# Hybrid decoder trunk: FFN input units taken in pairs, gate and up, on alternating PSUM banks

### What is the reference?

```
def swiglu(h, w_i, w_o):
    gt, up = jnp.split(h @ w_i, 2, axis=-1)
    return (jax.nn.silu(gt) * up) @ w_o
...
    mod = (c @ w_ada[l] + b_ada[l])                       # 9 blocks of 1024 per layer
    h = ada_norm(x, norm_gain[l, 0], mod shift, mod scale)
    x = x + 0.5 * mod gate * swiglu(h, w_ffn_in[l, 0], w_ffn_out[l, 0])
    (the mixer)
    h = ada_norm(x, ...)
    x = x + 0.5 * mod gate * swiglu(h, w_ffn_in[l, 1], w_ffn_out[l, 1])
```

### What was edited?

On TensorE, units from `first` on are taken two at a time: all four waits of the pair stand ahead, and a new helper `mm3_pair` issues, for each kt, the six matmuls of both units, gate and up in turn, so that each matmul goes to the other bank than the one before it. The last matmul of each unit increments `unit_done`. `ada_group` for both units stands behind the pair. On ScalarE and VectorE the splits inside the paired part move from n + 3 to n + 4 (`SLOTS`): ScalarE splits behind SiLU, VectorE behind the `hid` multiply of the odd unit, where n is the odd unit and it splits n - 1 + 4 and n + 4. At k = `first` one more split of n + 3 closes the seam, and the output stage leaves out its split at k = 0.

```diff
--- before.py
+++ after.py
@@ -465,6 +465,15 @@
             nc.tensor.matmul(out, a, rl, start=False, stop=False)
             return nc.tensor.matmul(out, b, rh, start=False, stop=stop)
 
+        def mm3_pair(outs, slots, col, rh, rl, start, stop):
+
+            for out, s in zip(outs, slots):
+                nc.tensor.matmul(out, whi[:, s, col:col + P], rh, start=start, stop=False)
+            for out, s in zip(outs, slots):
+                nc.tensor.matmul(out, whi[:, s, col:col + P], rl, start=False, stop=False)
+            return [nc.tensor.matmul(out, wlo[:, s, col:col + P], rh, start=False, stop=stop)
+                    for out, s in zip(outs, slots)]
+
         def st_in_count(i):
 
             return 16 * (i // 2 + 1 + (1 if i >= 4 else 0))
@@ -667,7 +676,7 @@
                 if f == 1:
                     wait(pe, "tail_evac", L)
                     wait(pe, "ada_turned", 0, ADA_BLOCKS.index((L, 7)))
-                for k in range(U_IN):
+                for k in range(first):
                     n = unit(L, si, k)
                     unit_ready(pe, n)
                     b = (k + 3 * f) % 4
@@ -678,25 +687,37 @@
                     elif f == 0 and L:
                         group_done(pe, L - 1, "out1", 4 + (b + 1) % 4)
                     for kt in range(KT):
-                        if k < first:
-                            if k == 0:
-                                ul, ub = u_of(L, 2 * f)
-                                wait(pe, "u_lo", ul, ub * KT + U_LAST[kt])
-                            last = mm3(BK[b][:, 0:UW], n % SLOTS, kt * P, uH[:, kt], uL[:, kt], kt == 0, kt == KT - 1)
-                            if k == 0 and kt == 5:
-                                if f == 1:
-                                    add_squares(L, 2, KT - 2)
-                                add_squares(L, 2 * f, KT - 1)
-                            if k == 1 and kt == 4:
-                                spread_root(L, 2 * f)
-                            continue
+                        if k == 0:
+                            ul, ub = u_of(L, 2 * f)
+                            wait(pe, "u_lo", ul, ub * KT + U_LAST[kt])
+                        last = mm3(BK[b][:, 0:UW], n % SLOTS, kt * P, uH[:, kt], uL[:, kt], kt == 0, kt == KT - 1)
+                        if k == 0 and kt == 5:
+                            if f == 1:
+                                add_squares(L, 2, KT - 2)
+                            add_squares(L, 2 * f, KT - 1)
+                        if k == 1 and kt == 4:
+                            spread_root(L, 2 * f)
+                    last.then_inc(unit_done, 1)
+                for k in range(first, U_IN, 2):
+                    n = unit(L, si, k)
+                    for e in range(2):
+                        unit_ready(pe, n + e)
+                        if k + e >= 4:
+                            group_done(pe, L, si, k + e - 4)
+                        elif L:
+                            group_done(pe, L - 1, "out1", 4 + (k + e + 1) % 4)
+                    for kt in range(KT):
                         if (L, f, k) == (0, 0, 0):
                             pe.wait_ge(set_dve, 2 + KT + 1 + kt + 1)
                         elif k == first and kt % 2 == 0:
                             wait(pe, "h_lo", L, f * 8 + kt // 2)
-                        last = mm3(BK[b][:, 0:NT], n % SLOTS, kt * P, hH[:, kt], hL[:, kt], kt == 0, kt == KT - 1)
-                    last.then_inc(unit_done, 1)
+                        last = mm3_pair([in_bank(f, k + e)[:, 0:NT] for e in range(2)],
+                                        [(n + e) % SLOTS for e in range(2)], kt * P, hH[:, kt], hL[:, kt],
+                                        kt == 0, kt == KT - 1)
+                    for m in last:
+                        m.then_inc(unit_done, 1)
                     ada_group(L, si, k)
+                    ada_group(L, si, k + 1)
                 for k in range(U_OUT):
                     n = unit(L, so, k)
                     t, part = k // 3, k % 3
@@ -1309,11 +1330,13 @@
                             wait(act, "hid_f", e, p_)
                             a(hidH[:, p_], hid[:, p_ % 2, 0:NT], ACT.Copy).then_inc(S["hid_hi"], 1)
                     elif k % 2 == 0:
+                        if k == first:
+                            split_hi(act, n + LOOK)
                         unit_used(act, n)
                         a(sil[:, pair % 2, 0:NT], in_bank(f, k)[:, 0:NT], ACT.Silu).then_inc(evac["A"], 1)
-                        split_hi(act, n + LOOK)
+                        split_hi(act, n + SLOTS)
                     else:
-                        split_hi(act, n + LOOK)
+                        split_hi(act, n + SLOTS)
                         if (L, f, k) == (0, 0, 13):
                             small_act()
                         group_done(act, L, si, k)
@@ -1322,7 +1345,8 @@
                 load_sqrt(L)
                 l, sub = (L, 1) if f == 0 else (L + 1, 0)
                 for k in range(U_OUT):
-                    split_hi(act, unit(L, so, k) + LOOK)
+                    if k:
+                        split_hi(act, unit(L, so, k) + LOOK)
                     if k % 3 == 0 and k:
                         square(L, (2 * f + 1) * KT + k // 3 - 1)
                         if final:
@@ -1772,7 +1796,8 @@
 
                 for k in range(U_IN):
                     n, pair = unit(L, si, k), k // 2
-                    split_lo(dve, n + LOOK)
+                    if k <= first:
+                        split_lo(dve, n + LOOK)
                     ps = in_bank(f, k)
                     if k < first:
                         if k == 0:
@@ -1805,6 +1830,8 @@
                         unit_used(dve, n)
                         group_done(dve, L, si, k - 1)
                         tt(hid[:, pair % 2, 0:NT], sil[:, pair % 2, 0:NT], ps[:, 0:NT], ALU.mult).then_inc(evac["V"], 1)
+                        split_lo(dve, n - 1 + SLOTS)
+                        split_lo(dve, n + SLOTS)
                         low_hidden(pair)
                     if (L, f, k) == (0, 0, 12):
                         small_start()
```

### What did one profiled run look like?

The page is one execution under the profiler, slowest core; times in us unless marked ns, Lnnn a source line. Parts: engine busy times, 40 slices in busy tenths (PEclk is TensorE's granted clock), DMA queues, the critical chain, the costliest instruction groups (busy, mean ns, idle before and its releaser), DMA issues.

```text
span 1476.6 us, 33211 instructions
## 1 busy us (share of the span) xinstructions
PE 1440.7 (98%) x14126; PEld 1373.2 (93%) x14126; DVE 948.2 (64%) x1572; ACT 754.0 (51%) x1145; POOL 140.8 (10%) x155
## 2 busy tenths in 40 slices
PE   6999999999999999999999999999999999999998
PEld 4999999998989999999999999999898899999998
DVE  3655546789965777555575545578997667855553
ACT  2554435765446466444464444467642555644443
POOL 1030000023320120000000000001233102000000
PEclk9999999999999999999999999999999999999999
DMA  9689897688796676888957889877789857578661
GB/s 340 199 242 268 234 262 210 185 250 241 213 261 193 179 200 181 244 247 250 256 163 220 230 244 268 230 193 220 225 239 255 249 152 202 166 217 230 183 188 41
DMA packets 460036, 323.75 MB, mean 219 GB/s; under 512 B 11219, under 2 KB 435707, under 8 KB 459890
## 3 DMA queue, kind: packets, MB, share of 16 engines
q1 hardware_dynamic: 452240, 299.96, 72.0%
q0 software_dynamic: 6880, 20.41, 5.0%
q10 hardware_dynamic: 770, 1.27, 0.2%
HBM read 313.29 MB, written 8.37 MB: 218 GB/s over the span
## 4 chain that ended last, share of the span: by engine, by line
PE 84%; DVE 8%; DMA 3%; issue 2%; SPq 1%; ACT 1%; DVEq 0%; ACTq 0%
PE bank L464 26%; PE bank L465 25%; PE bank L466 25%; PE bank L627 4%; DVE wlo L429 3%; DMA raw<-in_w_ada 2%; SPq L517 1%; DMA first<-in_w_ada 1%; ACT whi L421 1%; PE bank L819 1%; PE bank L838 0%; DVE qA L1571 0%; PE bank L639 0%; DMA raw<-in_w_ffn_in 0%; DVE scA L1932 0%
## 5 line engine op out<-in xcount | busy, mean ns | idle before, releaser
L429 DVE TENSOR_TENSOR wlo<-raw,whi 128x1024 fp32r<-128x1024 f32 (+1 forms) x436 | 530.1, 1230 | 354.3 <-ACT whi L421 353.3
L464 PE MATMUL bank<-hH,whi 128*128 128x264 f32 x2048 | 590.3, 288 | 0.3 <-DVE wlo L429 0.3
L465 PE MATMUL bank<-hL,whi 128*128 128x264 f32 x2048 | 582.9, 285 | 0.0
L466 PE MATMUL bank<-hH,wlo 128*128 128x264 f32 x2048 | 582.3, 284 | 0.0
L421 ACT ACTIVATE whi<-raw 128x1024 fp32r<-128x1024 f32 (+1 forms) x436 | 444.0, 1034 | 229.9 <-PE bank L466 164.6
L464 PEld LDWEIGHTS bank<-hH,whi 128*128 128x128 f32 x2048 | 388.1, 190 | 16.3 <-issue 14.6
L465 PEld LDWEIGHTS bank<-hL,whi 128*128 128x128 f32 x2048 | 388.5, 190 | 0.0
L466 PEld LDWEIGHTS bank<-hH,wlo 128*128 128x128 f32 x2048 | 386.5, 189 | 0.0
L464 PE MATMUL bank<-hidH,whi 128*128 128x264 f32 x704 | 201.5, 286 | 0.0
L466 PE MATMUL bank<-hidH,wlo 128*128 128x264 f32 x704 | 200.0, 284 | 0.0
L465 PE MATMUL bank<-hidL,whi 128*128 128x264 f32 x704 | 199.5, 283 | 0.0
(11 more groups left out here) (321 smaller groups left out, 1664.3 us busy)
## 6 DMA issues: line engine op xcount, KB each, us to landing
raw<-in_w_ffn_in SPq DMA_DIRECT2D x176, 512.0 KB, 5.4
raw<-in_w_ada SPq DMA_DIRECT2D x128, 512.0 KB, 4.5
raw<-in_w_in SPq DMA_DIRECT2D x120, 512.0 KB, 5.3
raw<-in_w_ffn_out SPq DMA_DIRECT2D x64, 512.0 KB, 6.2
raw<-in_w_ffn_out SPq DMA_DIRECT2D x32, 384.0 KB, 6.3
first<-in_w_ada SPq DMA_DIRECT2D x16, 512.0 KB, 12.2
raw<-in_w_out SPq DMA_DIRECT2D x16, 512.0 KB, 5.1
out<-st POOLq DMA_DIRECT2D x12, 512.0 KB, 5.0
```

Of the source, the lines that this page charges most:

```text
L429: nc.vector.tensor_tensor(wlo[:, s, 0:w], raw[:, r, 0:w], whi[:, s, 0:w].bitcast(F), ALU.subtract).then_inc(lo_done, 1)
L464: nc.tensor.matmul(out, a, rh, start=start, stop=False)
L465: nc.tensor.matmul(out, a, rl, start=False, stop=False)
L466: return nc.tensor.matmul(out, b, rh, start=False, stop=stop)
```

### How long did it take before?

| | |
|---|---|
| median of three timed runs | 1474.3 us |
| span of the profiled execution | 1476.6 us |
| time of that execution beside its span | not given; the span alone is known |
| TensorE busy | 1440.7 us (98%) |
| VectorE busy | 948.2 us (64%) |
| ScalarE busy | 754.0 us (51%) |
| HBM traffic over the span | 218 GB/s |

### What did the forecast say?

TensorE was taken as the bound, nearly all of the chain running through mm3's matmuls. Matmuls 0, late start + 2.85, clock + 1.5, w_ada wait - 0.8, small_end + 0.5 made + 4.0 us: 1478.3 us, range 1472 to 1486.

### Did it help?

Change in run time: +0.57%.

The changed kernel is slower: a median of 1482.4 us over six runs (1478.75 to 1486.4) against 1473.97 us over six of the kernel before (1471.59 to 1475.6); ratio 1.0057, 95% interval 1.0044 to 1.0070, that is 8.4 us, between 6.5 and 10.3. The forecast was 4.0 us.

A forecast was written before the change was run, and what follows sets the result against it.

The forecast's parts named there:

- The matmuls: 3648 reordered matmuls of the FFN input stages: bank changes leave the 120.8 ns step alone, 0 us.
- rival 2: Paired matmuls: alternating banks shortens the step by up to 9.1 ns, giving 1445 to 1461 us; chance 0.15.
- The late start: Start of first stage: all 48 matmuls of units 0 and 1 wait until 39.8 us, + 2.85 us.
- The clock: Start of first stage: TensorE's 2.8 us idle drops the granted clock to 0.50 for 3.41 us, + 1.5 us.
- The refills: Splits and w_ada loads behind pairs: bursts end 1.87 us early, nothing lost; the wait at 102.19 goes, - 0.8 us.
- small_end: Units 12 to 19, first stage: with small_act and small_end, splits end at 17.9 against 17.4 needed, + 0.5 us once.
- The sum: Whole kernel: + 2.85 + 1.5 - 0.8 + 0.5 = + 4.0 us, giving 1478.3 us.
- Rival 1: Start of first stage: late start without the clock's fall, + 2.5 us, 1476.8 us; chance 0.25.
- Rival 3: The 14 w_ada groups and pairs behind them: refill comes late, 0.7 us each, + 10 us, 1488; chance 0.10.
- Rival 4: Inside the stages: changing banks at consecutive matmuls makes the clock fall, + 20 us, 1498; chance 0.02.

The follow-up runs named there:

- e1: Changed kernel with both units of a pair accumulating into one bank, matmul order kept: 47.04 us for units 28 to 43 of the last stage.
- e4: Changed kernel with its very first pair run as before, unit 0 and then unit 1: 1478.24 us, ratio 1.0023.
- e10: Changed kernel with hH and hL side by side in one tensor, row tiles 576 columns apart: 46.51 us for units 28 to 43.
- e6: Changed kernel with row tiles of hH and hL 272 columns apart instead of 264: 46.61 us for units 28 to 43.
- e9: Kernel before with hH and hL side by side in one tensor, row tiles 576 columns apart: 46.76 us for units 28 to 43.
- e8: Kernel before with a new row tile at every matmul (whi x hH, whi x hL, then wlo x hH): 2.90 us a unit.
- e5_pad_before: Kernel before with row tiles of hH and hL 272 columns apart instead of 264: 46.51 us for units 28 to 43.

### Why was the prediction right in direction and half in size?

- **The matmuls.** This is the step that failed: "I take 0 for this part". In the stretches without w_ada a matmul cost 1.7 ns more, which on 3648 matmuls would be 6.1 us. The traces show a little less. A pair with a w_ada group behind or inside it and the pair after it took 13.77 us together, where four units took 13.68 before, 0.09 us and not 0.16. With 14 such groups that makes 5.1 us, and it agrees with the last three input stages, which are 3.7 us longer for 54 pairs. That the bank plays no part was right, and e1 shows it. The mistake was to ask only about the bank. The reorder also changed the sequence in which the row tiles are read, and that has a price that the trace of before held, in steps of 116 to 129 ns by place; I had seen only their mean. The 9.1 ns of rival 2 rest on rows that I misread: the trace has two records to an f32 matmul (the four warm-up matmuls stand as x8), so the eight rows are four matmuls, and that a record's 223 ns are two passes of 111.7 is a reading no run tests. The value lay inside the bounds that I gave (36 us of loss), which were too wide to decide anything.
- **The late start.** Right: TensorE waited for `split_lo` of unit 1 behind the eight hL tiles, 2.85 us by the forecast. Together with the clock, forecast at 4.35 us, it came to 5.0 us by e4, to 5.1 us by the mean of the profiles, and to 4.5 us in the two profiles compared above (2.3 us of later start and 2.2 us of longer first pair).
- **The clock.** It did fall. The size of 1.5 us was that of one 3.41 us stretch, and 1.4 us was found where there was one; in the profile of the changed kernel there were two, 2.3 us. The idle time was also longer than the 2.8 us that I read, 4.4, because the warm-up matmuls of this run began 1.2 us earlier and met the full clock (1.99 us, against 3.29 in the earlier trace rows).
- **The refills.** Right: outside the first pair TensorE waited for no `wlo` in any input stage. The w_ada wait of the earlier trace rows behind unit 20 is gone, the group runs in one piece:

```profile
108.27 1.93 PE L636 MATMUL bank<-raw,cst 128*32 128x256 f32 x32
```

- **small_end.** Forecast 0.5 us. The gap stood where it was expected, just before unit 20, and was 0.04 us in the changed kernel's profile; in others of the pair order it went up to 0.3 us (e10). The second `wlo` was done 17.4 us after the end of unit 13 where the sum had 17.9, and the longer pairs asked for it at 17.6 and not 17.4.
- **The sum.** 4.5 - 0.8 + 5.1 = 8.8 us by the terms as they were found in the two profiles, the 8.8 us of the stages; 8.4 us (6.5 to 10.3) measured. The forecast of 4.0 us lacked the 5.1. The mixers' spread of some us sits between these parts in every run, so the agreement to half a us is partly luck.
- **The rivals.** Rival 1 (no fall of the clock) is out. Rival 2 (a shorter step) is out: the step is longer. Rival 3 (late refills) is out. Rival 4 is out: with the bank changed at every matmul the granted clock stayed 1.00 in the stages. What the Trainium skill tells of cycling through banks (TensorE: Matmul & The Clock Gate, A second HAM failure mode: psum-queue depth-cycling) goes by short idle times of TensorE between groups of matmuls. The stretches read here have none, and the oscillation is not seen. The N / 2.4 + 2.5 ns of the Trainium skill (TensorE: Matmul & The Clock Gate, Back-to-back issue gap) would be 112.5 ns for all orders and placements. The page calls it the gap of an isolated matmul and gives other figures where each matmul has a weight load, none of them for 264 columns. The runs, with a weight load each, gave means of 120.8 to 122.5 ns, and these decide.

### What carries over to other kernels?

A reorder of matmuls that leaves their number, shape and operands alone can still move the step, here by up to 1.4%: compare the distance of starts place by place, not its mean, and try it in two placements of the moving tensor before you ascribe it to banks or weights. Before waits are drawn together at the head of a larger group, look at the first group of the program, where one of them may stand behind work that the others ran beside, and at the clock after the idle time that this opens.

### What did the runs show of the hardware?

The step between fp32r matmuls of 264 columns, nominally equal, went from 116 to 132 ns by the place in the sequence, repeatable to 1 ns in the kernel before. It depended on the addresses of the moving tiles: 1056, 1088 or 2304 bytes between row tiles gave three patterns and, for unit order, 5.80, 5.81 and 5.85 us per 48 matmuls, for pair order 5.88, 5.83 and 5.81 (an eighth of the stretches above). The periods fit an offset within 256 bytes in e6 and e9 (four and one row tile), and in e8 too, where the eight of it say little, as a unit has only eight row tiles. They do not fit in e5_pad_before, whose steps repeat after eight row tiles where this asks for four. So that the addresses and their sequence do it is shown; which part of the address, and by what conflict, stays open. A placement in which all offsets of hH and hL agree was not tried.
